# Accumulating the dilation-16 attention output into the dilation-4 PSUM tile

## The chip, the cores and the metric

The program runs on all 8 cores of one Trainium2 chip. Each core works on one sequence of the batch by itself and no core talks to another. The metric is the device time, in microseconds, of the slowest core.

## The reference, cut to what matters

The model is two layers, each with a token mixer, a cross-attention and a gated feed-forward block. The change touches the dilated attention of the mixer and the order of work in the feed-forward block.

```python
DILATED_PATTERNS = ((128, 1), (512, 4), (2048, 16))
def dilated_attention_mixer(q, k, v, cos, sin):
    q = apply_rope(q.reshape(B, S, ATT_HEADS, HEAD_DIM), cos, sin)   # 8 heads of 64, S = 2048
    k = apply_rope(k.reshape(B, S, ATT_HEADS, HEAD_DIM), cos, sin)
    outs, lses = zip(*[dilated_window_attn(q, k, v, w, d) for (w, d) in DILATED_PATTERNS])
    wts = jax.nn.softmax(jnp.stack(lses, 0), axis=0)
    o = jnp.sum(wts[..., None] * jnp.stack(outs, 0), axis=0)
...
    h = rms_norm(x, g_ffn_pre[l])
    u = causal_dwconv(h @ w_up[l], ffn_conv_w[l], ffn_conv_b[l])
    gt, up = jnp.split(u, 2, axis=-1)
    y = (jax.nn.gelu(gt) * up) @ w_down[l]
    x = x + rms_norm(y, g_ffn_post[l])
```

For each dilation d the sequence falls into d interleaved subsequences, cut into blocks of 128 tokens; a query sees its own block up to itself and the block before. With dilation 16 there are 16 subsequences of one block each. The weighting of the three outputs by their log-sum-exp is the same as adding up the three unnormalised outputs and the three denominators and dividing once.

## The kernel before, in words

Every instruction is recorded into one list by helpers (`mm` for TensorE, `act` and `copy` for ScalarE, `tt` and `stt` for VectorE). Each engine then runs its own part of the list in the order of recording, with semaphore waits worked out from the names of the tiles read and written. There is no other planner: the order in the source is the order on each engine. Matrix products go to eight PSUM tiles of 128 x 512 f32, taken in turn by `psum()`.

Attention works on pairs of heads, four pairs a layer. For each pair, rope and the V tiles are made first, then a list `units` is run. A unit has a part `a` (the scores of up to 512 query columns on TensorE, their exponential on ScalarE into one of four `PT` tiles, the mask multiplication on VectorE) and a part `b` (the products of the probabilities with V, "PV" here, on TensorE, 128 columns each). The part `b` of a unit is recorded two units after its part `a`. V has ones beside it, so that the same product gives the denominators.

For each head `hh` of a pair, pattern 0 (dilation 1) has 8 units, whose results ScalarE copies into the accumulator `ACC[hh]`. Pattern 1 (dilation 4) has 8 units, two for each residue `r_`; after the second, VectorE adds the 512 columns of the PSUM tile to `ACC[hh][:, r_:S:4]`. Pattern 2 (dilation 16) has 4 units of four residues each; each takes a PSUM tile of its own, and VectorE adds it to `ACC[hh]` with a step of 16. The order is pattern by pattern, with both heads inside each pattern. After the last unit, ScalarE makes the reciprocals of the denominators (a logarithm and an exponential for each head), two DMAs move them to the other half of the partitions, and VectorE multiplies.

The feed-forward block runs in two halves of 1024 tokens. In each half a stream of 88 products of 512 columns ("up") feeds a chain of ScalarE and VectorE work that ends in the tiles `G`, one for each of 22 chunks `gc` and each of two token blocks `tq`. Then `comp_d` is called for eight output blocks `oc`, each with two sums of 22 products over `gc` ("down"), which ScalarE copies out of PSUM. In the first half, the normalisation of the second half's tokens, `ffn_pre(1)`, is recorded ahead of the products of `oc` 0: for each of two token blocks ScalarE makes 8 squares, TensorE sums them with 8 products against ones, ScalarE makes a logarithm and an exponential, and VectorE writes 8 normalised tiles `HF`, which the second half's up products read.

Of the kernel before, what the change touches and what calls it, by code (L numbers as in the profile page):

```python
# [8 lines left out]
ALU = mybir.AluOpType  # L9

S = 2048
D = 1024
NL = 2
TB = 512
# [28 lines left out]
class Prog:  # L43
# [42 lines left out]
        self.lw = {}  # L86
        self.rd = {}

    def mm(self, out, lhsT, rhs, start, stop, r, w):
        self.add("pe", lambda e: e.matmul(out, lhsT, rhs, start=start, stop=stop), r, w)  # L90

    def act(self, out, in_, func, r, w, bias=None, scale=None):
        kw = {}
# [103 lines left out]
def build(nl=NL, taps=()):  # L197
# [31 lines left out]
    with es:  # L229
# [7 lines left out]
        def a_f32(off, n):  # L237
            assert off % 4 == 0
            return arena[:, off // 4: off // 4 + n]

        def a_bf(off, n):
            assert off % 4 == 0 and n % 2 == 0
            return arena[:, off // 4: off // 4 + n // 2].bitcast(BF16)
# [11 lines left out]
        ONES = a_bf(alloc(128 * 2), 128)  # L255
        IDENT = a_bf(alloc(128 * 2), 128)
        PERMT = a_bf(alloc(128 * 2), 128)
        CST = a_f32(alloc(16 * 4), 16)
        SQ = a_bf(alloc(4 * TB * 2), 4 * TB).rearrange("p (a t) -> p a t", a=4)
        RS = a_f32(alloc(2 * TB * 4), 2 * TB).rearrange("p (a t) -> p a t", a=2)  # L260
# [32 lines left out]
        P.memset("dve", CST[:, 1:2], 1.0, ["CST"])  # L293
        P.memset("dve", CST[:, 2:3], 0.0, ["CST"])
        P.memset("dve", ONES, 1.0, ["ONES"])
        for l in range(NL):
            P.dma("sp", PAR[:, l, :], par[l], [], ["PAR"], "setup")
        P.dma("pool", MSK.rearrange("p a t -> p (a t)"), msk_d, [], ["MSK"], "setup2")
# [98 lines left out]
        for l in range(nl):  # L397
# [27 lines left out]
            for p in range(4):  # L425
# [108 lines left out]
                for pat in range(3):  # L534
# [6 lines left out]
                    for hh in range(2):  # L541
# [35 lines left out]
                        elif pat == 1:  # L577
                            for r_ in range(4):
                                for g2 in range(2):
                                    mm_list = []  # L580
                                    for jj in range(2):
                                        m_ = 2 * g2 + jj
                                        nq = 256 if m_ < 3 else 128
                                        ksl = slice(512 * r_ + 128 * m_, 512 * r_ + 128 * m_ + 128)
                                        qsl = slice(512 * m_ + r_, min(512 * (m_ + 2), S), 4)
                                        mm_list.append((256 * jj, nq, KTP[0], ksl, qsl))
                                    a_fn = score_unit(pat, hh, (r_, g2), mm_list, 512 if g2 < 1 else 384, 0)

                                    def b_fn(pat=pat, hh=hh, r_=r_, g2=g2, vb=vb, vk=vk, acck=acck):
                                        pi, ptk = ring[(pat, hh, (r_, g2))]  # L590
                                        if g2 == 0:
                                            pso_state[(pat, hh)] = psum()
                                        pso, pok = pso_state[(pat, hh)]
                                        for jj in range(2):
                                            i = 2 * g2 + jj
                                            oc = slice(128 * i, 128 * i + 128)
                                            first = True
                                            if i > 0:
                                                if jj == 0:
                                                    pprev, pprevk = ring[(pat, hh, (r_, g2 - 1))]  # L600
                                                    rhs0 = PT[:, pprev, 384:512]
                                                    k0 = pprevk
                                                else:
                                                    rhs0 = PT[:, pi, 128:256]
                                                    k0 = ptk
                                                P.mm(pso[:, oc], VA[:, vb, 4 * r_ + i - 1, hh, :], rhs0, True, False, [vk, k0], [pok])
                                                first = False
                                            P.mm(pso[:, oc], VA[:, vb, 4 * r_ + i, hh, :], PT[:, pi, 256 * jj:256 * jj + 128],
                                                 first, True, [vk, ptk], [pok])
                                        if g2 == 1:  # L610
                                            accv = ACC[hh][:, r_:S:4]
                                            P.tt("dve", accv, pso[:, :], accv, ALU.add, [pok, acck], [acck])
                                    units.append(("s", a_fn, b_fn))
                        else:
                            for rg in range(4):
                                mm_list = []
                                for jj in range(4):
                                    r_ = 4 * rg + jj
                                    sl = slice(r_, S, 16)
                                    mm_list.append((128 * jj, 128, KTP[1], slice(128 * r_, 128 * r_ + 128), sl))  # L620
                                a_fn = score_unit(pat, hh, rg, mm_list, 512, 1)

                                def b_fn(pat=pat, hh=hh, rg=rg, vb=vb, vk=vk, acck=acck):
                                    pi, ptk = ring[(pat, hh, rg)]
                                    pso, pok = psum()
                                    for jj in range(4):
                                        r_ = 4 * rg + jj
                                        P.mm(pso[:, 128 * jj:128 * jj + 128], VA[:, vb, r_, hh, :], PT[:, pi, 128 * jj:128 * jj + 128],
                                             True, True, [vk, ptk], [pok])
                                    accv = ACC[hh].rearrange("p (j r) -> p r j", r=16)[:, 4 * rg:4 * rg + 4, :]  # L630
                                    psov = pso[:, :].rearrange("p (r j) -> p r j", r=4)
                                    P.tt("dve", accv, psov, accv, ALU.add, [pok, acck], [acck])
                                units.append(("s", a_fn, b_fn))
                emit_rope_and_v({1: vt_unit()[1], 3: v_unit(0)[1], 5: v_unit(1)[1]})
                def ktp3():
                    P.copy("act", KTP[1].rearrange("p (r j) -> p r j", r=16), KT.rearrange("p (j r) -> p r j", r=16), KTK, RTK)
# [284 lines left out]
            for half in range(2):  # L921
# [64 lines left out]

                def comp_d(oc, wbk):
                    db, dk = wbk
                    if half == 0 and oc == 0:
                        ffn_pre(1)  # L990
                    for tq in range(2):
                        ps, pk = psum()
                        for gc in range(NGC):
                            P.mm(ps[:, :], WD[:, db, gc, :], G[:, gc, tq * TB:(tq + 1) * TB], gc == 0, gc == NGC - 1,
                                 [dk, "G%d.%d" % (gc, tq)], [pk])
                        P.copy("act", YFv[tq][:, oc, :], ps[:, :], [pk], ["YF%d.%d" % (oc, tq)])
# [108 lines left out]
```

How the kernel before makes its waits and increments, by code:

```python
        def run_stream(stream, e):  # L152
            waited = {}
            for op in ops:
                if op.stream != stream:
                    continue
                reqs = {}
                for j in op.deps:
                    dj = ops[j]
                    if exempt(op, dj):
                        continue
                    if reqs.get(dj.chan, 0) < dj.val:
                        reqs[dj.chan] = dj.val
                for c, v in reqs.items():
                    if waited.get(c, 0) < v:
                        e.wait_ge(sems[c], v)
                        waited[c] = v
                inst = op.fn(e)
                if op.val is not None:
                    inst.then_inc(sems[op.chan], 16 if op.dma else 1)
            if stream == "sp":
                for c in chans:
                    if waited.get(c, 0) < cnt[c]:
                        e.wait_ge(sems[c], cnt[c])
```

## Time and profile before

| what | value |
|---|---|
| median of the 2 runs | 3161.37 us (3156.64 to 3166.11) |
| the profiled execution's own time | 3171.34 us |
| its span on the slowest core (core 6) | 3169.8 us |
| spans of the eight cores | 3145.0 to 3169.8 us |
| TensorE busy, slowest core | 2436.9 us (77% of the span) |
| ScalarE busy | 1693.0 us (53%) |
| VectorE busy | 1598.1 us (50%) |

A row of the view of windows gives the stretch, its length, then for PE, PEld, DVE, ACT and POOL the busy time with the number of instructions, then TensorE's granted clock as a share of full speed (0.50 is 1.2 GHz, 1.00 is 2.4 GHz), the DMA share and GB/s. A row of the timeline gives the start, the time taken, the engine, line and operation, the number of merged instructions, and in brackets the idle time before and what ended it. The profile is of one execution, on its slowest core, and times in it count from the start of that core's span. "PE" is TensorE's matrix products, "PEld" its weight loads, "DVE" VectorE, "ACT" ScalarE, "POOL" GpSimd. All products are recorded on one line of a helper (L90), so they are told apart by their shape and their place in time. Matrix products overlap in the pipeline, so the distance between the starts of two of them, not the duration of one, tells what one costs; the starts of the weight loads show that distance.

### The profile page before, as it was taken

To read this page: it belongs to the slowest core of one execution; us is meant where nothing else is said; L and a number is where in the kernel's file an instruction comes from. 1 tells how busy PE (TensorE), PEld (TensorE's weight loads), DVE (VectorE), ACT (ScalarE), POOL (GpSimd) and SP (SyncE) were. 2 spreads that over 40 slices of the span, in tenths; PEclk is the share of its full clock that TensorE was granted. 3 is DMA by queue.
4 is the path that set the end of the run, shared out by engine and by line. 5 is a ranking of instruction groups with operands and counts; after the bars stand their busy time and mean duration, and the time that the engine had idled before them with its cause. 6 is when DMAs were issued, how large, how long until landed. Compare 5 with 4: busy or idle time off the path is not lost.

```text
span 3169.8 us, 37477 instructions; the slowest of 8 cores (3145.0 to 3169.8 us)
## 1 busy us (share of the span) xinstructions
PE 2436.9 (77%) x11120; PEld 1059.4 (33%) x11120; DVE 1598.1 (50%) x2414; ACT 1693.0 (53%) x3095; POOL 211.4 (7%) x392
## 2 busy tenths in 40 slices
PE   4777778456796997898767777763858969799983
PEld 1333333122442443343323333321314324343431
DVE  3554551336026893596255555414350369809932
ACT  4655543545255783486265565245444558817831
POOL 1000000000100110010010000000101001001100
PEclk9667669777897998899876666776969979899996
DMA  5112210011512452343222111100314225333433
GB/s 154 32 35 51 44 24 4 14 30 26 85 30 31 67 89 40 57 76 64 47 49 50 31 26 39 27 4 10 50 27 70 41 34 77 59 68 61 72 63 118
DMA packets 69011, 156.42 MB, mean 49 GB/s; under 512 B 9040, under 2 KB 11344, under 8 KB 65744
## 3 DMA queue, kind: packets, MB, share of 16 engines
q0 software_dynamic: 53424, 109.67, 22.1%
q1 hardware_dynamic: 15392, 44.37, 5.4%
q8 instruction: 96, 1.57, 0.2%
q14 instruction: 99, 0.81, 0.1%
HBM read 246.87 MB, written 8.39 MB: 81 GB/s over the span
## 4 chain that ended last, share of the span: by engine, by line
PE 54%; DVE 19%; ACT 11%; issue 8%; DMA 7%; DVEq 0%; ACTq 0%; SPq 0%; POOL 0%; POOLq 0%
PE ps L90 54%; DVE arena L107 11%; DVE arena L101 7%; ACT arena L98 6%; ACT arena L111 3%; DMA arena<-memT 1%; DMA arena<-sin 1%; DMA arena<-cos 1%; DMA arena<-w_mkv 1%; DMA arena<-arena 1%; DMA arena<-xT 1%; ACT L98 1%; DVE arena L119 1%; DVEq L166 0%; DMA arena<-w_dn 0%
## 5 line engine op out<-in xcount | busy, mean ns | idle before, releaser
L90 PE MATMUL ps<-arena 128*128 128x512 bf16 (+3 forms) x11120 | 2436.9, 377 | 689.4 <-ACT arena L98 229.2
L90 PEld LDWEIGHTS ps<-arena 128*128 128x128 bf16 (+1 forms) x11120 | 1059.4, 105 | 2066.5 <-issue 1177.8
L107 DVE SCALAR_TENSOR_TENSOR arena<-arena 128x512 f32<-128x512 f32 (+3 forms) x1116 | 819.2, 761 | 714.7 <-ACT arena L98 675.7
L101 DVE TENSOR_TENSOR arena<-arena 128x512 bf16<-128x512 f32 (+6 forms) x796 | 502.1, 633 | 415.7 <-ACT arena L98 313.7
L111 ACT COPY arena<-ps 128x512 f32<-128x512 f32 x624 | 361.5, 581 | 517.3 <-PE ps L90 484.8
L98 ACT ACTIVATE arena<-arena 128x512 bf16<-128x512 f32 (+4 forms) x746 | 482.4, 696 | 147.5 <-DVE arena L107 80.8
L98 ACT ACTIVATE arena<-ps,arena 128x512 f32<-128x512 f32 (+1 forms) x458 | 344.2, 759 | 137.4 <-PE ps L90 111.2
L101 DVE TENSOR_TENSOR arena<-ps,arena 128x512 f32<-128x512 f32 (+1 forms) x336 | 271.6, 828 | 237.3 <-PE ps L90 185.9
L98 ACT ACTIVATE arena<-ps 128x512 bf16<-128x512 f32 (+1 forms) x448 | 248.2, 578 | 195.3 <-PE ps L90 133.4
L111 ACT CAST arena<-ps 128x256 bf16<-128x256 f32 (+1 forms) x384 | 174.1, 461 | 272.3 <-PE ps L90 254.2
L111 ACT COPY arena<-arena 128x2 f32<-128x2 f32 (+1 forms) x368 | 117.2, 320 | 35.5 <-DVE arena L101 35.2
L126 POOL DMA_DIRECT2D arena<-w_up x176 | 92.9, 529 | 569.0 <-PE ps L90 567.9
L98 ACT ACT_TABLE_LOAD x47 | 60.3, 1283 | 98.6 <-PE ps L90 47.2
L107 DVE SCALAR_TENSOR_TENSOR arena<-ps,arena 128x512 f32<-128x512 f32 x16 | 10.3, 686 | 117.2 <-PE ps L90 117.2
L126 POOL DMA_DIRECT2D arena<-w_in x40 | 21.2, 534 | 686.8 <-PE ps L90 684.6
L104 DVE TENSOR_SCALAR arena<-arena 128x128 bf16<-128x128 bf16 (+1 forms) x132 | 37.7, 285 | 51.7 <-ACT arena L111 34.4
L82 POOL MEMSET arena<- 128x1 f32 x15 | 1.5, 98 | 833.5 <-DVE arena L101 441.6
L126 POOL DMA_DIRECT2D arena<-w_dn x32 | 16.9, 532 | 351.1 <-PE ps L90 351.1
L111 ACT CAST arena<-arena 128x512 bf16<-128x512 f32 (+1 forms) x20 | 16.6, 868 | 31.1 <-DVE arena L107 31.1
L126 POOL DMA_DIRECT2D arena<-w_out x32 | 16.9, 528 | 183.5 <-PE ps L90 182.4
L126 POOL DMA_DIRECT2D arena<-w_mo x32 | 16.9, 528 | 139.6 <-PE ps L90 138.5
L126 POOL DMA_DIRECT2D arena<-w_mkv x32 | 16.9, 528 | 105.1 <-PE ps L90 102.5
(12 smaller groups left out, 47.4 us busy)
## 6 DMA issues: line engine op xcount, KB each, us to landing
arena<-w_up POOLq DMA_DIRECT2D x176, 256.0 KB, 3.9
arena<-w_dn POOLq DMA_DIRECT2D x32, 704.0 KB, 7.2
arena<-w_in POOLq DMA_DIRECT2D x40, 256.0 KB, 4.4
arena<-xT SPq DMA_DIRECT2D x8, 1024.0 KB, 18.0
arena<-cos SPq DMA_DIRECT2D x32, 256.0 KB, 4.2
arena<-sin SPq DMA_DIRECT2D x32, 256.0 KB, 3.7
arena<-arena SPq DMA_DIRECT2D x16, 512.0 KB, 4.2
arena<-w_out POOLq DMA_DIRECT2D x32, 256.0 KB, 3.7
```

The lines of the kernel that those rows point to most:

```text
L82: op = Op("pool", lambda e: e.memset(dummy_ap, 0.0), deps, False)
L90: self.add("pe", lambda e: e.matmul(out, lhsT, rhs, start=start, stop=stop), r, w)
L98: self.add("act", lambda e: e.activation(out=out, in_=in_, func=func, **kw), r, w)
L101: self.add(eng, lambda e: e.tensor_tensor(out=out, in0=in0, in1=in1, op=op), r, w)
L104: self.add(eng, lambda e: e.tensor_scalar(out=out, in0=in0, scalar1=s1, scalar2=s2, op0=op0, op1=op1), r, w)
L107: self.add(eng, lambda e: e.scalar_tensor_tensor(out=out, in0=in0, scalar=scalar, in1=in1, op0=op0, op1=op1), r, w)
L111: self.add("act", lambda e: e.copy(out=out, in_=in_), r, w)
L119: self.add("dve", lambda e: e.tensor_tensor_scan(out=out, data0=d0, data1=d1, initial=0.0, op0=ALU.mult, op1=ALU.add), r, w)
L126: self.add(q, lambda e: e.dma_start(out=out, in_=in_), r, w, dma=True, chan="d_" + chan)
```

## The change

Dilation 16 loses its own PSUM tiles, its own VectorE additions and its place behind dilation 4. For each head and each residue `r_` modulo 4, the four dilation-16 residues `r_`, `r_`+4, `r_`+8, `r_`+12 form one unit, run right after the two dilation-4 units of `r_`, and their PV products accumulate into the same PSUM tile, each into every fourth column. One VectorE addition then takes the sum of both patterns into `ACC[hh]`. So that products may accumulate into parts of the tile in any order, the tile is first cleared by a product of a new tile `ZERO` (128 x 128 zeros) with 512 mask columns, and all PV products of the tile are accumulating ones. The list now runs head by head: dilation 4 and 16 of head 0, then of head 1. Separately, `ffn_pre(1)` is recorded ahead of output block 2 instead of output block 0.

```diff
-    def mm(self, out, lhsT, rhs, start, stop, r, w):
-        self.add("pe", lambda e: e.matmul(out, lhsT, rhs, start=start, stop=stop), r, w)
+    def mm(self, out, lhsT, rhs, start, stop, r, w, skip=False):
+        if skip:
+            self.add("pe", lambda e: e.matmul(out, lhsT, rhs, start=start, stop=stop, skip_group_check=True), r, w)
...
+        ZERO = a_bf(alloc(128 * 2), 128)
...
+        P.memset("dve", ZERO, 0.0, ["ZERO"])
...
                                         if g2 == 0:
                                             pso_state[(pat, hh)] = psum()
+                                            P.mm(pso_state[(pat, hh)][0][:, :], ZERO, MSK[:, 0, :], True, True,
+                                                 ["ZERO", "MSK"], [pso_state[(pat, hh)][1]])
...
-                                                P.mm(pso[:, oc], VA[:, vb, 4 * r_ + i - 1, hh, :], rhs0, True, False, [vk, k0], [pok])
-                                                first = False
+                                                P.mm(pso[:, oc], VA[:, vb, 4 * r_ + i - 1, hh, :], rhs0, False, True, [vk, k0], [pok],
+                                                     skip=True)
                                             P.mm(pso[:, oc], VA[:, vb, 4 * r_ + i, hh, :], PT[:, pi, 256 * jj:256 * jj + 128],
-                                                 first, True, [vk, ptk], [pok])
-                                        if g2 == 1:
-                                            accv = ACC[hh][:, r_:S:4]
-                                            P.tt("dve", accv, pso[:, :], accv, ALU.add, [pok, acck], [acck])
+                                                 False, True, [vk, ptk], [pok], skip=True)
                                     units.append(("s", a_fn, b_fn))
+                                mm_list = []
+                                for q_ in range(4):
+                                    r2 = r_ + 4 * q_
+                                    mm_list.append((128 * q_, 128, KTP[1], slice(128 * r2, 128 * r2 + 128), slice(r2, S, 16)))
+                                a_fn = score_unit(2, hh, r_, mm_list, 512, 1)
+
+                                def b_fn(hh=hh, r_=r_, acck=acck):
+                                    pi, ptk = ring[(2, hh, r_)]
+                                    pso, pok = pso_state[(1, hh)]
+                                    for q_ in range(4):
+                                        r2 = r_ + 4 * q_
+                                        P.mm(pso[:, q_:TB:4], VA[:, 0, r2, hh, :], PT[:, pi, 128 * q_:128 * q_ + 128],
+                                             False, True, ["VA0", ptk], [pok], skip=True)
+                                    accv = ACC[hh][:, r_:S:4]
+                                    P.tt("dve", accv, pso[:, :], accv, ALU.add, [pok, acck], [acck])
+                                units.append(("s", a_fn, b_fn))
                         else:
...
-                                    pso, pok = psum()
...
-                                    accv = ACC[hh].rearrange("p (j r) -> p r j", r=16)[:, 4 * rg:4 * rg + 4, :]
-                                    psov = pso[:, :].rearrange("p (r j) -> p r j", r=4)
-                                    P.tt("dve", accv, psov, accv, ALU.add, [pok, acck], [acck])
-                                units.append(("s", a_fn, b_fn))
+                            pass
...
-                    if half == 0 and oc == 0:
+                    if half == 0 and oc == 2:
                         ffn_pre(1)
```

## Rows read from the trace of the kernel before

**Rows 1.** The page: busy us, share of the span and instructions by engine.

```profile
PE 2436.9 (77%) x11120; PEld 1059.4 (33%) x11120; DVE 1598.1 (50%) x2414; ACT 1693.0 (53%) x3095; POOL 211.4 (7%) x392
```

**Rows 2.** The page: the chain that ended last, by engine.

```profile
PE 54%; DVE 19%; ACT 11%; issue 8%; DMA 7%; DVEq 0%; ACTq 0%; SPq 0%; POOL 0%; POOLq 0%
```

**Rows 3.** Windows: patterns 1 and 2 of the eight pairs, last and sum.

```profile
1964.20:1989.17 24.97, 24.97 (x136) 11.06 (x137) 20.08 (x35) 11.39 (x21) 0.00 (x0) 0.50 0.00 1
sum 196.47, PE 196.46 PEld 87.00 DVE 157.50 ACT 89.82 POOL 0.00; mean PE 24.56 PEld 10.87 DVE 19.69 ACT 11.23 POOL 0.00
```

**Rows 4.** Chain in order of time, the last pair: start us, us, what.

```profile
1964.20 24.97 PE ps L90 x134
...
1989.92 1.92 ACT arena L98
...
2002.45 2.30 DVE arena L101
```

**Rows 5.** Groups by shape, pattern 2 of the last pair: busy us, mean ns.

```profile
L101 DVE TENSOR_TENSOR arena<-ps,arena 128x512 f32<-128x512 f32 x7 | 7.3, 1048 | 0.0
```

**Rows 6.** Timeline, pattern 1 (first two) and pattern 2 (last two), last pair.

```profile
1976.31 0.13 PEld L90 LDWEIGHTS ps<-arena 64*128 64x128 bf16 x2 [0.20 <-issue]
...
1976.74 0.34 PEld L90 LDWEIGHTS ps<-arena 128*128 128x128 bf16 x4 [0.30 <-issue]
...
1980.29 0.57 PEld L90 LDWEIGHTS ps<-arena 64*128 64x128 bf16 x4 [0.20 <-issue]
...
1981.30 0.34 PEld L90 LDWEIGHTS ps<-arena 128*128 128x128 bf16 x4 [0.44 <-issue]
```

**Rows 7.** Timeline of weight loads between products of 512 columns, feed-forward down.

```profile
1485.42 0.15 PEld L90 LDWEIGHTS ps<-arena 128*128 128x128 bf16 x1 [0.28 <-issue]
...
1487.56 0.15 PEld L90 LDWEIGHTS ps<-arena 128*128 128x128 bf16 x1 [0.28 <-issue]
```

**Rows 8.** Windows: the stretch of rows 7, and one at full clock.

```profile
1485.42:1487.56 2.14, 2.14 (x7) 0.74 (x6) 0.00 (x0) 0.46 (x1) 0.00 (x0) 0.50 0.00 0
1222.00:1241.00 19.00, 19.00 (x90) 8.59 (x89) 1.06 (x2) 2.35 (x5) 1.06 (x2) 1.00 0.39 65
```

**Rows 9.** Timeline, layer 0, first half: from the last `G` to block 2.

```profile
1202.82 1.28 DVE L101 TENSOR_TENSOR arena<-arena 128x512 bf16<-128x512 f32 x2
...
1203.60 4.27 ACT L98 ACTIVATE arena<-arena 128x512 bf16<-128x512 f32 x8 [3.01 <-DVE arena L101]
...
1204.37 4.01 PE L90 MATMUL ps<-arena 128*128 128x512 bf16 x8 [14.35 <-ACT arena L98]
...
1222.00 0.58 ACT L111 COPY arena<-ps 128x512 f32<-128x512 f32 x1 [4.43 <-PE ps L90]
...
1240.99 0.58 ACT L111 COPY arena<-ps 128x512 f32<-128x512 f32 x1 [4.16 <-PE ps L90]
```

**Rows 10.** Timeline, layer 0, second half: from the last `G` to block 1.

```profile
1483.78 1.29 DVE L101 TENSOR_TENSOR arena<-arena 128x512 bf16<-128x512 f32 x2
1484.62 27.62 PE L90 MATMUL ps<-arena 128*128 128x512 bf16 x120 [6.89 <-DVE arena L101]
...
1500.89 0.58 ACT L111 COPY arena<-ps 128x512 f32<-128x512 f32 x1 [4.16 <-PE ps L90]
```

**Rows 11.** Timeline, layer 1: the same points of first half, then second half.

```profile
2757.23 1.28 DVE L101 TENSOR_TENSOR arena<-arena 128x512 bf16<-128x512 f32 x2
2758.01 2.19 ACT L98 ACTIVATE arena<-arena 128x512 bf16<-128x512 f32 x4 [3.01 <-DVE arena L101]
...
2775.85 0.59 ACT L111 COPY arena<-ps 128x512 f32<-128x512 f32 x1 [3.67 <-PE ps L90]
...
2794.84 0.58 ACT L111 COPY arena<-ps 128x512 f32<-128x512 f32 x1 [4.16 <-PE ps L90]
...
3038.11 1.29 DVE L101 TENSOR_TENSOR arena<-arena 128x512 bf16<-128x512 f32 x2
...
3056.28 0.58 ACT L111 COPY arena<-ps 128x512 f32<-128x512 f32 x1 [4.16 <-PE ps L90]
```

More of the change, by code:

```diff
@@ L87, in barrier @@
         self.rd = {}
-    def mm(self, out, lhsT, rhs, start, stop, r, w):
-        self.add("pe", lambda e: e.matmul(out, lhsT, rhs, start=start, stop=stop), r, w)
+    def mm(self, out, lhsT, rhs, start, stop, r, w, skip=False):
+        if skip:
+            self.add("pe", lambda e: e.matmul(out, lhsT, rhs, start=start, stop=stop, skip_group_check=True), r, w)
+        else:
+            self.add("pe", lambda e: e.matmul(out, lhsT, rhs, start=start, stop=stop), r, w)
     def act(self, out, in_, func, r, w, bias=None, scale=None):
@@ L596, in b_fn @@
                                             oc = slice(128 * i, 128 * i + 128)
-                                            first = True
                                             if i > 0:
@@ L610, in b_fn @@
-                                        if g2 == 1:
-                                            accv = ACC[hh][:, r_:S:4]
-                                            P.tt("dve", accv, pso[:, :], accv, ALU.add, [pok, acck], [acck])
+                                                 False, True, [vk, ptk], [pok], skip=True)
                                     units.append(("s", a_fn, b_fn))
-                        else:
[L615 to L624, printed above, removed]
-                                    pso, pok = psum()
[L626 to L629, printed above, removed]
-                                    accv = ACC[hh].rearrange("p (j r) -> p r j", r=16)[:, 4 * rg:4 * rg + 4, :]
-                                    psov = pso[:, :].rearrange("p (r j) -> p r j", r=4)
-                                    P.tt("dve", accv, psov, accv, ALU.add, [pok, acck], [acck])
-                                units.append(("s", a_fn, b_fn))
```

## The prediction

> **What bounds the kernel now.** Begin with the busy shares: no engine is full over the whole span, and TensorE leads with 77% [rows 1]. The chain that ended last puts 54% of the span on TensorE, 19% on VectorE and 11% on ScalarE [rows 2], so the bound changes from stage to stage and an edit is worth what its own stage says. Two stages are touched.
>
> The first is the stretch of each head pair in which patterns 1 and 2 run. Taken by windows, its eight occurrences (four pairs, two layers) last 196.47 us together, and TensorE is busy in 196.46 of them; VectorE has 157.50 us of work there and ScalarE 89.82 [rows 3]. The granted clock is 0.50. In the chain the last pair's stretch is one piece of 24.97 us of TensorE without a wait for anybody; only behind it come ScalarE's logarithm at 1989.92 and VectorE's product at 2002.45 [rows 4]. So here TensorE, at its lower level of 1.2 GHz, sets the time, and the reader should check each edit for what it does to TensorE's list. That the ends of products are modelled could deceive, so the spacing of the weight loads is a second reading: in pattern 1, 384 score columns take 1976.74 - 1976.31 = 0.43 us [rows 6]. At 1.2 GHz 384 columns are 0.32 us, and 0.11 us is left for the step from products of 64 rows to products of 128.
>
> The second is the start of the down products in the first half of the feed-forward block. VectorE ends the last two tiles `G` at 1202.82 + 1.28, ScalarE starts the squares of `ffn_pre(1)` at 1203.60, TensorE's first product follows at 1204.37 after 14.35 us of idleness, and the first copy out of a down product comes only at 1222.00 [rows 9]. In the second half, which has no `ffn_pre`, TensorE goes on at 1484.62 after 6.89 us of idleness, with the last products of a sum whose first 20 it could already do [rows 10].
>
> **The change, part by part.** The sum is made against the profiled execution, 3171.34 us (span 3169.8), which is 0.3% above the median of the runs, 3161.37, and carried over to the median as a difference.
>
> *Removed: 64 VectorE additions* (4 for each head, 2 heads, 4 pairs, 2 layers), 1.048 us each [rows 5], 67 us of VectorE. I cost it at nothing on the path: it lies beside TensorE's stretch, which is full without it [rows 3]. At the end of a pair two additions were left and one remains, but ScalarE starts the other head's logarithm at 1989.92 with two passes of 1.92 us to do first [rows 4], and those cover the addition. Neither the scores nor the PV products change in number.
>
> *Added: 64 clearing products of 512 columns.* Each stands on TensorE ahead of the tile's PV products. At the clock of this stretch 512 columns cost the distance of weight loads at the same clock: (1487.56 - 1485.42) / 5 = 0.428 us [rows 7], in a window granted 0.50 [rows 8]. At the full level it would be 19.00 / 88 = 0.216 us (four sums of 22 products in the window; its count has two cut at its ends) [rows 8]. The stretch is granted 0.50, so 64 x 0.428 = +27.4 us. Bounds: 64 x 0.216 = 13.8 us below; above, a step of its own of 0.11 us for each, as between scores and PV [rows 6], makes 64 x 0.54 = 34.4. No cover is taken: TensorE has no idle time there. The wait for the PSUM tile's last reader, VectorE, was on the first PV product and is now on the clearing product; a residue takes four of the eight tiles (three for scores, one for PV), so that reader worked two residues back.
>
> *Moved: 256 PV products of 128 columns into every fourth column of PSUM.* No row shows a product with a stepped output. The nearest rows are products with a stepped input. With a step of 4 elements (pattern 1), 384 columns take 0.43 us with the step to 128 rows; with a step of 16 (pattern 2), 512 columns take 1981.30 - 1980.29 = 1.01 us [rows 6]. The same 512 at the first pace would be 0.43 + 0.107 = 0.54 us, where 0.107 is a quarter of 0.428, so the long step costs (1.01 - 0.54) / 4 = 0.12 us a product. From these two, the output's step costs between 0 and 256 x 0.12 = 30 us. A gain is excluded: the columns are as many. I take 0: the output's step is 4 elements like that of the first row, and at the full level the port takes 512 results in 0.216 us [rows 8], twice the pace that the half clock asks of it.
>
> The Trainium skill speaks against this. "PSUM — Partial Sum Buffer", section "Specifications (TRN2)", states lines of 8 bytes and that any non-contiguous pattern slows matmuls significantly. The step here is 16 bytes. By my reading of the rows the sum has nothing for it; by the page the sum would have something, for which it gives no figure. No row shows a stepped output, so the trace neither agrees nor disagrees, and it is one of the rivals below.
>
> *Order.* Dilation 16 now needs its keys and its V tiles earlier. Both are made ahead of pattern 1 (the V tiles by the unit that starts the stretch), so it waits for nothing new. For one residue of a head VectorE now does three masks and one addition; before, the same three masks came with two additions, so nothing queued on it gets later.
>
> *Moved: `ffn_pre(1)`, past output blocks 0 and 1.* What moves is 16 squares, 16 products against ones, two logarithms, two exponentials and 16 VectorE products; no DMA is in it. The down weights sit in two buffers, and the load for block 2 on the GpSimd queue waits for block 0's products as before; it now lands beside block 1 and TensorE's wait for the squares. The price comes from two templates. Before, from the last `G` to the copy of block 2's first sum: 1240.99 - 1202.82 = 38.17 us [rows 9]. After, first the second half's pattern, last `G` to the last copy of block 1: 1500.89 - 1483.78 = 17.11 us [rows 10]. Then the copy of 0.58 us, because the squares queue behind it on ScalarE. Then the time from the first square to the first copy behind it, 1222.00 - 1203.60 = 18.40 us [rows 9]. That makes 36.09, a gain of 2.1 us. Layer 1 by the same sum: 37.61 before; 18.17 + 0.58 + 17.84 = 36.59 after; a gain of 1.0 [rows 11]. Together -3.1 us. What is won is that 20 of block 0's products run while VectorE finishes `G`; what takes most of it back is a second cold start and TensorE's wait for the squares, which the move doesn't remove but only puts behind block 1. Bounds: all 20 products free at 0.216 us in two layers, -8.6; and -3.1 + 8.6 = +5.5 if none of them is hidden. The `HF` tiles are read only by the second half, six blocks or 6 x 44 x 0.216 = 57 us later.
>
> *Nothing:* the clearing of `ZERO` is one VectorE instruction in the setup, beside loads; the new argument of `mm` is the recorder's.
>
> Sum: 27.4 + 0 + 0 - 3.1 = +24.3 us. Profiled execution: 3195.6; median: 3161.4 + 24.3 = 3186.
>
> **The rivals.**
>
> *The stepped output is slow.* Place: the 256 products, all on TensorE in the stretch that is full. Price: 0.12 us each, +30 us, 3216. For it: the one long step that the trace shows costs that much. Against: the short step is free, and the port's pace at the full level. It decides the sign by the 2% bound (63 us) only if a product costs (63 - 24) / 256 = 0.15 us more than now, that is if 128 columns took 0.26 us instead of 0.107: 3225 and more. (The page named above is on this rival's side, without a price.)
>
> *VectorE sets the pace in secret.* If what isn't columns in the stretch were waits for VectorE, the 67 us removed would let it shrink. A pair has 16 units of pattern 1 (896 columns each) and 8 of pattern 2 (1024 each): 22528 columns, 22528 / 512 x 0.428 = 18.8 us of the 24.97 [rows 4]. At most 6.1 us a pair could go, 49 in all: 3186 - 49 = 3137. For it: VectorE is at 157.50 of 196.47. Against: 24 units with two steps of 0.11 us are 5.3 us, and the 32 long-stepped scores are 3.8 us more [rows 6], so TensorE's own list already fills the 6.1 us (the piece begins behind the first scores).
>
> *The clock rises.* Sixty-four dense products go into stretches granted 0.50. If that lifted half of the stretch to 1.00, half of 8 x (22528 + 4096) columns at 0.428 - 0.216 us for 512 would be saved: 44 us, 3142; all of it 3098. Against: the clock stayed at 0.50 through stretches in which TensorE never rested [rows 3], and the mixture of pattern 2's short products stays.
>
> *The move hides nothing,* because VectorE's last `G` hold up block 0 from its first product: +8.6 us against the forecast, 3195.
>
> **How the numbers follow.** Forecast, 3186, own range 3167 (both clearing at full clock and the move at its best) to 3201 (both at their worst): 0.63. Stepped output slow: 0.18, of which 0.06 beyond 3225. VectorE's pace: 0.08. Clock: 0.08, of which 0.02 below 3098. The move: 0.03. The range holds 3160 to 3218: the forecast's own range, the stepped output at its row's price, and on the low side the clearing products half hidden with the move at its best, 3161.4 + 13.7 - 8.6, and a little of the clock's rise. About 2% is what a measurement of this kernel can tell from no change. Faster by over 2%: 0.02 (the clock's end). Slower by over 2%: 0.07. Within: 0.91. The likeliest result is thus a loss of 0.8%, which such a measurement calls the same.
>
> **What would show it.** Each of the eight stretches grows by 3.4 us, still full of TensorE and granted 0.50, with VectorE's busy time there down by 8 us: right. PV products into stepped columns start 0.107 us apart: the output's step is free; 0.2 or more: the first rival. A shorter stretch at 0.50: VectorE's pace. Blocks 0 and 1 copied some 17 us behind the last `G`, then 18 us to block 2: the move as costed. The prediction is wrong if the stretch's clock differs from 0.50 or if stepped output costs more than the stepped input did.

## The result, and the profile after

The changed kernel took 3207.37 us (median) against 3162.56 for the one before: a ratio of 1.0143, with an interval of 1.0129 to 1.0157. That is some 45 us more, where 24 were forecast: inside the stated range of 3160 to 3218, outside the forecast's own of 3167 to 3201, and by the 2% bound no change. In some executions, whatever the kernel, the cores of a die run some per cent longer at a lower granted clock, and these are left out of every ratio and every mean here.

The page of the changed kernel (its profiled execution took 3205.72 us, span 3204.2 on core 6), busy time by engine, then the chain that ended last by engine:

```profile
PE 2489.5 (78%) x11184; PEld 1082.0 (34%) x11184; DVE 1545.6 (48%) x2351; ACT 1692.6 (53%) x3095; POOL 211.4 (7%) x392
...
PE 58%; DVE 16%; ACT 10%; DMA 8%; issue 7%; DVEq 0%; SPq 0%; ACTq 0%; POOL 0%; POOLq 0%
```

TensorE has 52.6 us more to do and VectorE 52.5 us less [rows 1]; TensorE's share of the chain rose from 54% to 58% and VectorE's fell from 19% to 16% [rows 2]. In the stretch below, work went from an engine that had room to the one that had none. In the code after, accumulating PV products are recorded on L91 and all other products on L93.

Windows of the stretch of patterns 1 and 2, from the first PV product to the last score, for the last pair, and the sum of the eight:

```profile
1993.68:2023.80 30.12, 30.12 (x140) 13.31 (x141) 15.78 (x29) 11.39 (x21) 0.00 (x0) 0.50 0.00 1
...
sum 240.96, PE 240.95 PEld 106.47 DVE 126.63 ACT 91.11 POOL 0.00; mean PE 30.12 PEld 13.31 DVE 15.83 ACT 11.39 POOL 0.00
```

Against [rows 3] the last pair's stretch grew by 30.12 - 24.97 = 5.15 us. It is still full of TensorE and still granted 0.50 (1.2 GHz). (The sums don't compare directly: two of the eight windows behind the 196.47 us of [rows 3] are 23.41 us long and end one dilation-16 unit too soon.) The same read for all 64 pairs of the eight cores, from the first to the last score of patterns 1 and 2, gives medians of 28.86 us before and 34.00 after: +5.14 a pair, +41.1 for eight.

Where it sits is in the weight loads. First the row of before that follows the last one of [rows 6], the scores behind four dilation-16 PV products:

```profile
1981.84 0.13 PEld L90 LDWEIGHTS ps<-arena 64*128 64x128 bf16 x2 [0.20 <-issue]
```

Then one residue of after: the four stepped PV products, the scores behind them, the clearing product, the next PV products, and the next residue's dilation-16 scores:

```profile
1995.60 0.56 PEld L91 LDWEIGHTS ps<-arena 128*128 128x128 bf16 x4 [0.30 <-issue]
1996.57 0.57 PEld L93 LDWEIGHTS ps<-arena 64*128 64x128 bf16 x4 [0.41 <-issue]
1997.59 0.10 PEld L93 LDWEIGHTS ps<-arena 128*128 128x128 bf16 x1 [0.44 <-issue]
...
1997.99 0.25 PEld L91 LDWEIGHTS ps<-arena 128*128 128x128 bf16 x2 [0.28 <-issue]
...
2000.92 0.57 PEld L93 LDWEIGHTS ps<-arena 64*128 64x128 bf16 x4 [0.41 <-issue]
```

Four dilation-16 PV products took 1981.84 - 1981.30 = 0.54 us before. With the stepped output they take 1996.57 - 1995.60 = 0.97. Within such a group the weight loads of two stepped products start 0.213 us apart, of two contiguous ones 0.107; four of either leave 0.11 to 0.12 us for the step to the scores. The clearing product stands at 1997.59, one to each residue. From one residue's dilation-16 scores to the next, 2000.92 - 1996.57 = 4.35 us go by. The experiments take that number apart.

The feed-forward block, layer 0, first half, from the last `G` to the first copy of output block 2:

```profile
1220.78 1.28 DVE L104 TENSOR_TENSOR arena<-arena 128x512 bf16<-128x512 f32 x2
...
1221.61 16.54 PE L93 MATMUL ps<-arena 128*128 128x512 bf16 x67 [6.90 <-DVE arena L104]
...
1238.23 0.58 ACT L114 COPY arena<-ps 128x512 f32<-128x512 f32 x1 [4.16 <-PE ps L93]
1238.72 4.26 ACT L101 ACTIVATE arena<-arena 128x512 bf16<-128x512 f32 x8
...
1256.89 0.59 ACT L114 COPY arena<-ps 128x512 f32<-128x512 f32 x1 [4.21 <-PE ps L93]
...
2793.89 1.29 DVE L104 TENSOR_TENSOR arena<-arena 128x512 bf16<-128x512 f32 x2
...
2830.33 0.59 ACT L114 COPY arena<-ps 128x512 f32<-128x512 f32 x1 [4.32 <-PE ps L93]
```

TensorE's wait ahead of block 0 is 6.90 us where it was 14.35 [rows 9]; the last copy of block 1 starts 17.45 us behind the last `G`; the squares follow on ScalarE, and block 2's first copy comes 18.2 us after their start. In all 36.11 us in layer 0 against 38.17 [rows 9], and 36.44 in layer 1 (the last two rows) against 37.61 [rows 11]: 3.2 us won. (Core 6 was quick in layer 1 of before: the median of its eight cores is 38.21 there, 38.17 in layer 0.)

### The profile page after: what moved, and what is told of

It reads as the page before. It is cut to its first block, busy times and chain, and to the rows that moved or that the text cites. A ratio compares the mean times of both kernels' runs of the same rounds, so it can differ in the third digit from the quotient of the medians.

```text
span 3204.2 us, 37380 instructions; the slowest of 8 cores (3189.8 to 3204.2 us)
## 1 busy us (share of the span) xinstructions
PE 2489.5 (78%) x11184; PEld 1082.0 (34%) x11184; DVE 1545.6 (48%) x2351; ACT 1692.6 (53%) x3095; POOL 211.4 (7%) x392
## 4 chain that ended last, share of the span: by engine, by line
PE 58%; DVE 16%; ACT 10%; DMA 8%; issue 7%; DVEq 0%; SPq 0%; ACTq 0%; POOL 0%; POOLq 0%
PE ps L93 55%; DVE arena L110 9%; DVE arena L104 6%; ACT arena L101 6%; PE ps L91 3%; ACT arena L114 3%; DMA arena<-cos 1%; DMA arena<-memT 1%; DMA arena<-sin 1%; DMA arena<-w_mkv 1%; DMA arena<-arena 1%; DMA arena<-xT 1%; ACT L101 1%; DVE arena L122 1%; DVEq L169 0%
## 5 line engine op out<-in xcount | busy, mean ns | idle before, releaser
L93 PE MATMUL ps<-arena 128*128 128x512 bf16 (+4 forms) x10480 | 2384.8, 383 | 656.6 <-ACT arena L101 204.3
L93 PEld LDWEIGHTS ps<-arena 128*128 128x128 bf16 (+1 forms) x10480 | 1005.9, 104 | 2003.2 <-issue 1115.5
L101 ACT ACTIVATE arena<-ps 128x512 bf16<-128x512 f32 (+2 forms) x448 | 248.2, 578 | 237.5 <-PE ps L93 209.5
L104 DVE TENSOR_TENSOR arena<-ps,arena 128x512 f32<-128x512 f32 (+1 forms) x272 | 205.7, 779 | 240.6 <-PE ps L93 191.6
L91 PE MATMUL ps<-arena 128*128 128x128 bf16 x704 | 136.9, 369 | 14.7 <-DVE arena L104 13.8
L91 PEld LDWEIGHTS ps<-arena 128*128 128x128 bf16 x704 | 81.2, 148 | 75.1 <-issue 75.1
```

Source lines behind the costliest of these rows:

```text
L101: self.add("act", lambda e: e.activation(out=out, in_=in_, func=func, **kw), r, w)
L104: self.add(eng, lambda e: e.tensor_tensor(out=out, in0=in0, in1=in1, op=op), r, w)
```

## The experiments

Each kernel differs from the changed kernel by its diff, except the one that starts from the kernel before. Ratios are to the kernel before. The measure that compares the kernels best is the mean of the eight core spans, averaged over the executions: it is 3153.5 us for the kernel before (31 executions) and 3196.5 for the changed one (7), +43.0. The 31 are three sets, each taken beside some of the experiments, with means of 3151.5, 3153.2 and 3155.7: differences of 2 to 4 us between kernels of different sets are not resolved.

### One part at a time

**The output without its step.**

```diff
-    P.mm(pso[:, q_:TB:4], VA[:, 0, r2, hh, :], ...
+    P.mm(pso[:, 128 * q_:128 * q_ + 128], VA[:, 0, r2, hh, :], ...
```

> Only the stepped output is undone: the dilation-16 products of the changed kernel write 128 neighbouring columns each instead of every fourth (so the sums of the two patterns land in wrong columns). Theory, output step: a product of 128 columns with the step takes 0.213 us instead of 0.107 at the lower clock, 256 of them are 27 us, so this kernel takes about 3180 us against the 3207 of the changed one, and its products start 0.107 us apart. Rival, accumulation: the products are slow because they add onto columns that were written a moment before, step or not; then nothing changes, 3207 us and 0.213 us apart.

Ratio to the kernel before 1.0044 (1.0022 to 1.0066), mean core span 3169.6 us over 5 executions. Two residues' dilation-16 scores, in the weight loads:

```profile
1974.33 0.57 PEld L93 LDWEIGHTS ps<-arena 64*128 64x128 bf16 x4 [0.20 <-issue]
...
1978.27 0.57 PEld L93 LDWEIGHTS ps<-arena 64*128 64x128 bf16 x4 [0.20 <-issue]
```

A residue takes 3.94 us instead of 4.35 (3.93 to the one after). The step of the output costs 0.42 us a tile, 0.106 a product: 27 us for 256. The time fell with it, by 3196.5 - 3169.6 = 26.9 us, as the theory said, and the rival, that adding onto fresh columns is slow, falls. This is the price that the forecast put at nothing and its first rival at 30 us.

**No clearing product.** The first PV product of the tile overwrites its own columns instead of adding to cleared ones:

```diff
-    P.mm(pso_state[(pat, hh)][0][:, :], ZERO, MSK[:, 0, :], True, True, ...
...
     P.mm(pso[:, oc], VA[:, vb, 4 * r_ + i, hh, :], PT[:, pi, 256 * jj:256 * jj + 128],
-         False, True, [vk, ptk], [pok], skip=True)
+         i == 0, True, [vk, ptk], [pok], skip=True)
```

> Only the clearing products are undone: the first PV product of each PSUM tile starts the accumulation by its flag, all others accumulate; the stepped output stays. Theory: each clearing product costs its 512 columns on a full TensorE, 0.40 to 0.43 us, less the first of each pair, which runs while TensorE waits for the first mask: 56 x 0.42 = 24 us, so 3183 us. Rival, cover: the clearing products run in time that TensorE would have waited anyway; then 3207 us.

Ratio 1.0068 (1.0049 to 1.0088), mean core span 3173.2 us over 3 executions.

```profile
1979.90 0.57 PEld L93 LDWEIGHTS ps<-arena 64*128 64x128 bf16 x4 [0.41 <-issue]
...
1983.83 0.57 PEld L93 LDWEIGHTS ps<-arena 64*128 64x128 bf16 x4 [0.41 <-issue]
```

A residue takes 3.93 us: a clearing product costs 4.35 - 3.93 = 0.42, the price of 512 columns at 1.2 GHz [rows 7]. The time fell by 3196.5 - 3173.2 = 23.3 us, somewhat less than 64 x 0.428 = 27.4.

**Neither: only the order and the move.** Dilation 16 has its own tile, contiguous columns and its own VectorE addition again, and the dilation-4 products start their own sums as before, in the new order and with the moved `ffn_pre`:

```diff
-    P.mm(pso_state[(pat, hh)][0][:, :], ZERO, MSK[:, 0, :], True, True, ...
...
...
+    if g2 == 1:
+        accv = ACC[hh][:, r_:S:4]
+        P.tt("dve", accv, pso[:, :], accv, ALU.add, [pok, acck], [acck])
...
-    pso, pok = pso_state[(1, hh)]
+    pso, pok = psum()
...
-    P.mm(pso[:, q_:TB:4], ..., False, True, ["VA0", ptk], [pok], skip=True)
+    P.mm(pso[:, 128 * q_:128 * q_ + 128], ..., True, True, ["VA0", ptk], [pok])
-    accv = ACC[hh][:, r_:S:4]
-    P.tt("dve", accv, pso[:, :], accv, ALU.add, [pok, acck], [acck])
+    accv = ACC[hh].rearrange("p (m q r) -> p r q m", q=4, r=4)[:, r_]
+    psov = pso[:, :].rearrange("p (q m) -> p q m", q=4)
+    P.tt("dve", accv, psov, accv, ALU.add, [pok, acck], [acck])
```

> The order and the move of the changed kernel alone: the dilation-16 unit of each residue stands behind the two dilation-4 units, but with a PSUM tile and a VectorE addition of its own, no clearing product and no stepped output. Against the kernel with runs of 32 columns this brings the 64 VectorE additions back and changes nothing else. Theory, VectorE is covered: TensorE needs 3.53 us for a residue either way, so the stretch and the time are those of the kernel with runs of 32. Rival, VectorE counts: 64 additions of 1.05 us, or a part of them, show, up to 67 us.

Ratio 0.9984 (0.9972 to 0.9995), mean core span 3145.2 us over 7 executions, against 3151.5 for the kernel before in the same set. The weight loads, two residues, and the group of VectorE's additions in that pair (columns: busy us, mean ns, idle before):

```profile
1962.20 0.57 PEld L93 LDWEIGHTS ps<-arena 64*128 64x128 bf16 x4 [0.20 <-issue]
...
1965.71 0.57 PEld L93 LDWEIGHTS ps<-arena 64*128 64x128 bf16 x4 [0.20 <-issue]
...
L104 DVE TENSOR_TENSOR arena<-ps,arena 128x512 f32<-128x512 f32 x16 | 16.9, 1059 | 0.1
```

A residue takes 3.51 us with two additions on VectorE in it. So 4.35 = 3.51 + 0.42 (clearing) + 0.42 (step). From here the two additions to TensorE's list cost 3196.5 - 3145.2 = 51.3 us together; taken one at a time from this base they are 3169.6 - 3145.2 = 24.4 (clearing) and 3173.2 - 3145.2 = 28.0 (step), sum 52.4.

**The merge without either price.** Can one tile take both patterns with no clearing and no lone columns? The PSUM tile is laid out by position in dilation 16: dilation 4 writes runs of 32 columns, dilation 16 runs of 128, and the addition undoes the layout.

```diff
+    pso4 = pso[:, :].rearrange("p (q m) -> p q m", q=4)
...
-    P.mm(pso[:, oc], VA[:, vb, 4 * r_ + i, hh, :], PT[:, pi, 256 * jj:256 * jj + 128],
-         False, True, [vk, ptk], [pok], skip=True)
+    P.mm(pso4[:, :, mc], VA[:, vb, 4 * r_ + i, hh, :], qm(PT[:, pi, 256 * jj:256 * jj + 128]),
+         i == 0, True, [vk, ptk], [pok], skip=True)
...
-    P.mm(pso[:, q_:TB:4], VA[:, 0, r2, hh, :], PT[:, pi, 128 * q_:128 * q_ + 128],
+    P.mm(pso[:, 128 * q_:128 * q_ + 128], VA[:, 0, r2, hh, :], PT[:, pi, 128 * q_:128 * q_ + 128],
...
-    accv = ACC[hh][:, r_:S:4]
+    accv = ACC[hh].rearrange("p (m q r) -> p r q m", q=4, r=4)[:, r_]
...
```

Here `mc` is the columns 32 `i` to 32 `i` + 32 and `qm` turns the probabilities into the same order; the clearing product is gone too.

> Both costs are taken away and the merged sum is kept: no clearing product, and the PSUM tile holds its columns sorted by residue, so that the dilation-16 products write 128 neighbouring columns and the dilation-4 products write four runs of 32 neighbouring columns, with their input stepped by 4 elements. Theory: runs of 32 cost nothing and an input step of 4 costs nothing at the lower clock; what is left of the change is the move and a shorter start of the stretch, so 3150 to 3157 us, 5 to 12 us below the kernel before. Rival, runs cost too: the 448 dilation-4 products slow down as the stepped ones did, +0.1 us each, about 3200 us. Rival, nothing left: 3162 us, as before.

Ratio 1.0001 (0.9964 to 1.0038), mean core span 3153.8 us over 8 executions. That rules out "runs cost too" (3200 us is a ratio of 1.012), but not one of the other two. The same kernel again:

> The kernel with runs of 32 columns once more, because its first interval spans 0.7%. Theory: as order_only, 0.2% below the kernel before (5 us). Rival: as before, within 0.1%.

Ratio 0.9984 (0.9938 to 1.003), mean core span 3151.3 us over 5 executions: the interval holds both the theory and the rival. Its trace says more:

```profile
1963.18 0.57 PEld L93 LDWEIGHTS ps<-arena 64*128 64x128 bf16 x4 [0.20 <-issue]
...
1966.70 0.57 PEld L93 LDWEIGHTS ps<-arena 64*128 64x128 bf16 x4 [0.20 <-issue]
...
L104 DVE TENSOR_TENSOR arena<-ps,arena 128x512 f32<-128x512 f32 x8 | 8.3, 1035 | 0.8 <-PE ps L91 0.8
```

A residue takes 3.52 us, as in the kernel with two additions, although VectorE has half as many. Taking 64 additions from VectorE is thus worth nothing here, and runs of 32 columns cost TensorE nothing. The only kernel shown to be faster than the one before is the one with order and move alone, by 0.2%; with the merge, no version is shown to gain more.

### The move

```diff
-    if half == 0 and oc == 2:
+    if half == 0 and oc == 0:
```

> Only the move is undone: the second half's normalisation stands ahead of output block 0 again. Theory: the move gains 3.2 us in two layers, so this kernel takes 3210 us, 38 us from the last G to the copy of block 2's first sum in layer 0. Rival, the move costs: below 3207 us.

Ratio 1.0129 (1.0108 to 1.0149) against 1.0143 with the move, mean core span 3196.1 us over 4 executions against 3196.5: the intervals overlap, and by time no gain shows. The trace, from the last `G` to block 2's first copy in layer 0:

```profile
1222.59 1.28 DVE L104 TENSOR_TENSOR arena<-arena 128x512 bf16<-128x512 f32 x2
...
1260.01 0.58 ACT L114 COPY arena<-ps 128x512 f32<-128x512 f32 x1 [4.16 <-PE ps L93]
```

37.42 us, where the changed kernel has 36.11. The opposite, the kernel before with the move alone (`oc == 0` to `oc == 2`):

> The kernel before with the move alone: the second half's normalisation ahead of output block 2. Theory: 3.2 us less than before in two layers, 0.1%, at the edge of what the rounds resolve, and 36.1 us from the last G to block 2's copy in layer 0. Rival, nothing or a loss: the same time or longer.

Ratio 0.9985 (0.9947 to 1.0024), mean core span 3151.9 us over 8 executions against 3153.2 in the same set: too wide for an effect of 0.1%. In its trace (products and copies on other lines, as in the kernel before):

```profile
1216.85 1.29 DVE L101 TENSOR_TENSOR arena<-arena 128x512 bf16<-128x512 f32 x2
...
1252.37 0.58 ACT L111 COPY arena<-ps 128x512 f32<-128x512 f32 x1 [3.87 <-PE ps L90]
```

35.52 us against 38.17 [rows 9]. Both are single cores, and they scatter; the medians of the eight cores compare better. From the kernel before to the move alone the block falls from 38.17 to 36.48 us in layer 0 and from 38.21 to 36.41 in layer 1; from the move undone to the changed kernel, from 37.71 to 36.14 and from 38.18 to 36.44. So both pairs show a gain of 3.3 to 3.5 us in two layers. It isn't lost in what follows: the first `G` of the second half comes 1.7 to 2.1 us sooner behind the last one of the first. That the whole time falls by as much is not shown.

### What about the stepped output is slow

**A step of 2 instead of 4.**

```diff
-    P.mm(pso[:, q_:TB:4], VA[:, 0, r2, hh, :], ...
+    P.mm(pso[:, 256 * (q_ // 2) + q_ % 2:256 * (q_ // 2) + 256:2], VA[:, 0, r2, hh, :], ...
```

> One size changed: the dilation-16 products write every second column of one half of the tile instead of every fourth column of all of it (so sums land in wrong columns). Theory, neighbours: PSUM takes two neighbouring columns in the time of one alone, so any step above 1 costs the same, products start 0.213 us apart and a residue takes 4.36 us. Rival, distance: the price grows with the step, products start less than 0.2 us apart and a residue takes 3.93 to 4.3 us.

One execution, 3200.64 us, mean core span 3195.2. The four PV products, then the scores behind them:

```profile
1996.39 0.56 PEld L91 LDWEIGHTS ps<-arena 128*128 128x128 bf16 x4 [0.30 <-issue]
1997.36 0.57 PEld L93 LDWEIGHTS ps<-arena 64*128 64x128 bf16 x4 [0.41 <-issue]
```

0.97 us, the same as with a step of 4: whether the columns lie two or four apart doesn't matter.

**Neighbouring columns in pairs,** the pairs four columns apart.

```diff
-    P.mm(pso[:, q_:TB:4], VA[:, 0, r2, hh, :], PT[:, pi, 128 * q_:128 * q_ + 128], ...
+    P.mm(pso[:, 256 * (q_ // 2):256 * (q_ // 2) + 256].rearrange("p (m s u) -> p s m u", s=2, u=2)[:, q_ % 2],
+         VA[:, 0, r2, hh, :], PT[:, pi, 128 * q_:128 * q_ + 128].rearrange("p (m u) -> p m u", u=2), ...
```

> The dilation-16 products write pairs of neighbouring columns with two columns left out between them (so sums land in wrong columns). Theory, neighbours: a pair is enough for the full pace, products start 0.107 us apart and a residue takes 3.93 us as with an output without a step. Rival, jumps: each break in the row of columns costs time, products start about 0.16 us apart or more and a residue takes 4.1 us or more.

One execution, 3173.0 us, mean core span 3165.6.

```profile
1965.16 0.35 PEld L91 LDWEIGHTS ps<-arena 128*128 128x128 bf16 x4 [0.30 <-issue]
1965.71 0.57 PEld L93 LDWEIGHTS ps<-arena 64*128 64x128 bf16 x4 [0.20 <-issue]
```

0.55 us: the whole price is gone as soon as two neighbouring columns (8 bytes) are written together. Every pair here begins at an even column; whether one that begins at an odd column would be free was not run.

**Overwriting instead of accumulating.** The stepped products go to a tile of their own, with an addition of its own:

```diff
...
-    pso, pok = pso_state[(1, hh)]
+    pso, pok = psum()
...
-         False, True, ["VA0", ptk], [pok], skip=True)
+         True, True, ["VA0", ptk], [pok])
```

> The stepped products go to a PSUM tile of their own and overwrite it (first and last of their sum), and VectorE adds both tiles; the clearing products stay. Theory, writing: the step itself costs, products start 0.213 us apart also when nothing is added up, a residue takes 4.36 us. Rival, adding: reading the old sum back is what costs at a step, overwriting products start 0.107 us apart and a residue takes 3.93 us.

One execution, 3199.3 us, mean core span 3191.3.

```profile
1989.46 0.56 PEld L93 LDWEIGHTS ps<-arena 128*128 128x128 bf16 x4 [0.31 <-issue]
1990.42 0.57 PEld L93 LDWEIGHTS ps<-arena 64*128 64x128 bf16 x4 [0.41 <-issue]
```

0.96 us. Nothing has to be read and added here, and it costs the same; so it isn't the accumulation.

**The same at the full clock.** A fixed time for each lone column, or TensorE cycles? The down products of the first half, output blocks 4 to 7, run at 2.4 GHz (`pv` is the tile's view that the products write):

```diff
+    pv = ps[:, :]
+    if half == 0 and oc >= 4:
+        pv = ps[:, :].rearrange("p (m q) -> p q m", q=4)
...
-    P.mm(ps[:, :], WD[:, db, gc, :], ...
+    P.mm(pv, WD[:, db, gc, :], ...
```

(The copy reads `pv` in the same order.)

> A place where the clock is granted in full: in the first half of each layer's feed-forward block, the down products of output blocks 4 to 7 (352 products of 512 columns in all) write every fourth column, four passes over the tile, and ScalarE's copy puts the columns back in order. Theory, time for each lone column: the step's price is a time of PSUM (0.213 us for 128 columns at the lower clock, 1.66 ns a column), whatever TensorE's clock, so a product takes about 0.85 us instead of 0.216. Rival, cycles: a lone column takes two of TensorE's cycles, 0.43 us a product at the full clock.

Windows of two sums of 22 contiguous products, then of one sum of 22 stepped ones (core 2):

```profile
1258.86:1268.36 9.50, 9.45 (x45) 4.29 (x45) 1.24 (x2) 1.17 (x3) 0.53 (x1) 1.00 0.32 44
...
1282.55:1291.99 9.44, 9.44 (x23) 3.06 (x22) 0.00 (x0) 0.58 (x2) 0.00 (x0) 1.00 0.00 0
```

Both are granted 1.00. A contiguous product of 512 columns takes 9.50 / 44 = 0.216 us, a stepped one 9.44 / 22 = 0.429. If a lone column cost a fixed time, the 1.66 ns that 0.213 us for 128 columns make at 1.2 GHz, a product of 512 would take 0.85 us. That theory was mine, and it fell; cycles hold: a lone column costs 0.429 / 512 = 0.84 ns at 2.4 GHz and 0.213 / 128 = 1.66 ns at 1.2 GHz, two cycles at either, a contiguous one a single cycle. The 352 stepped products of this run should add 352 x 0.213 = 75 us; the mean core span of its one execution is 3276.0 - 3196.5 = 79.5 us longer.

## Why the prediction was right, and where it was wrong

**What bounds the kernel: right.** The stretch stayed full of TensorE at 0.50, and every change to its list moved the time: +51.3 us for two additions worth 64 x 0.427 + 256 x 0.106 = 54.5 on the list.

**VectorE's additions at nothing: right.** The kernels with one and with two additions to a residue take 3.52 and 3.51 us for it. That VectorE would have 8 us less in each stretch was too much: in the last pair's it has 20.08 - 15.78 = 4.3 less [rows 3]. (The additions by themselves fall from 13 with 13.8 us to 7 with 7.5 in these windows; the others of a pair stand outside, and where instructions overlap the busy time counts them once.) The rival "VectorE sets the pace in secret" falls.

**The clearing products at 27.4: right in kind, a little high.** Each takes the 0.42 us forecast, but "TensorE has no idle time there" was not quite so. The first clearing of a pair stands inside TensorE's wait for the first mask, and the idle time just ahead of the first PV product is down to 1.65 us, from 2.67 in the trace of before and 1.93 with the new order alone:

```profile
1993.68 0.48 PE L91 MATMUL ps<-arena 128*128 128x128 bf16 x3 [1.65 <-DVE arena L104]
```

The last of a pair lies behind its last score, where ScalarE's logarithms set the pace (see "The sum"). Between the first score and the last there are six: 48 x 0.427 = 20.5 us. By time it was 23.3 (taken out of the changed kernel) to 24.4 (added to order and move).

**The stepped output at 0: wrong, and this is the step that failed.** Of the two bounds, 0 and 30 us, I took the lower one, by two arguments. The first, that a step of 4 elements was free on the input, carried a price from the reading side of the array to its writing side, which no row connected. The second, that "the port takes 512 results in 0.216 us [rows 8], twice the pace that the half clock asks of it", took the pace of contiguous columns for the pace of lone ones, and took for granted that the port's pace stays what it is when TensorE's clock is half. The runs show that a lone column takes two TensorE cycles, at the half clock as at the full one, so there was nothing in reserve. The price is 0.106 us a product, near the 0.12 of the bound from the long input step, but that nearness says nothing of the cause: the price is the same for a step of 2. On the list it is 23.7 us between first and last score (seven of eight tiles in a pair, 56 x 4 x 0.106), and 26.9 to 28.0 us by time. By the prediction's own sign (0.107 us apart: free; 0.2 or more: the first rival) the 0.213 us decide for the first rival, "the stepped output is slow". It was right in place and, within a few microseconds, in time (3216 against 3207); it named no mechanism, and its price came from a row of the input's side.

The Trainium skill, "PSUM — Partial Sum Buffer", section "Specifications (TRN2)", was right against the sum: the stepped output slows the products (0.213 us against 0.107). Its lines of 8 bytes agree with pairs being free (0.55 us for four products against 0.97). Its "any" non-contiguous pattern goes further than the runs do: pairs, and runs of 32 columns (3.52 us a residue against 3.51), are not contiguous either and cost nothing.

**Order at nothing: nearly.** No new wait came. The stretch with the new order alone is a little shorter, 28.50 us against 28.86 before, 2.9 for eight. A likely cause, not tested: the third unit of scores that TensorE does ahead of the first PV product is now one of dilation 16, of 1.01 us instead of some 0.5 [rows 6], and it fills a part of the wait for the first mask, which in the last pair is 1.93 us where it was 2.67.

**The move at -3.1: right in the block, not shown in the whole time.** 36.11 and 36.44 us stand where 36.09 and 36.59 were worked out, so the two templates from the second half and from `ffn_pre` itself held to 0.15 us. The rival that it hides nothing falls.

**The clock: right.** 0.50 in all eight stretches; the denser list didn't lift it.

**The sum.** In the traces, the stretches grow by 20.5 (clearing) + 23.7 (step) - 2.9 (order) = 41.3 us where 41.1 were measured, and the move takes 3.2 off: 38 us, the difference of the two profiled executions' mean core spans (3195.6 - 3157.7). By time over all executions, order and move give -6.3 (3145.2 against 3151.5 in the same set), clearing +24.4 and step +28.0: +46, against +43.0 between the two kernels. That the three totals, 38, 43 and 46 us, differ by up to 8 stays open; the sets of before differ among themselves by 4. The eight last tiles, behind the last score, don't account for it. In the last pair ScalarE's four passes for the denominators begin at 2024.58, head 0 first; the addition of head 1's last tile ends at 2026.35 + 1.10, before ScalarE has done head 0's two:

```profile
2024.58 7.84 ACT L101 ACTIVATE arena<-arena 64x2048 f32<-64x2048 f32 x4
...
2026.35 1.10 DVE L104 TENSOR_TENSOR arena<-ps,arena 128x512 f32<-128x512 f32 x1 [1.27 <-PE ps L91]
```

And from a pair's last score to the next pair's first it takes 42.80 us before and 42.81 after (medians over six such gaps on each of the eight cores).

Forecast were -3.1 (move), +27.4 and 0. The forecast's own range, up to 3201, missed; the stated range held because it reached up to the first rival's price. That this price, taken from a long step on the input, came within a few us of the output's is luck.

## What to carry to other kernels

Merging accumulations in PSUM moves an addition from VectorE to TensorE's list; where TensorE is the full engine, count only what its list gains. Lay out a shared PSUM tile so that each product writes at least two neighbouring f32 columns (0.55 us for four products here, against 0.97 for lone columns), and let a later reader undo the order; and let the first product overwrite instead of clearing with one of its own (0.42 us each). Where no row shows the resource that an edit leans on, as the writing side here, a price from the reading side is an analogy and not a bound: carry the dearer value in the sum, or say that the sum rests on a guess.

## What the runs showed of the hardware

Lone f32 columns of PSUM cost TensorE two cycles each at both levels of its clock (0.213 us for 128 columns at 1.2 GHz against 0.107; 0.429 us for 512 at 2.4 GHz against 0.216). At 1.2 GHz it is the same at a distance of 2 or 4 columns, and whether the product overwrites or accumulates. Pairs of neighbours (beginning at even columns) and runs of 32 cost what contiguous columns do: 0.55 us for four products with the step to the scores, and 3.52 us a residue.
